# Expert layer with full zero-padded context rows and a 64-column down operand, and a routing search of three bits a round

**Trace summary.** One profiled execution on the slowest core, in us unless ns is written; L12 is line 12 of the kernel. 1 busy time (PEld: TensorE's weight loads), 2 busy tenths in 40 slices (PEclk: granted clock), 3 DMA queues, 4 the chain that ended last, 5 costly groups with the idle time before them and its releaser, 6 DMA issues. The chain is left out here.

```text
span 3038.0 us, 48585 instructions
## 1 busy us (share of the span) xinstructions
PE 2704.5 (89%) x14043; PEld 2168.7 (71%) x14043; DVE 1835.3 (60%) x3350; ACT 1472.2 (48%) x2641; POOL 1252.9 (41%) x1157
## 2 busy tenths in 40 slices
PE   6999697999999999999999979980489999999991
PEld 3899555577868786877787868870368888888880
DVE  2444324777767776777677744338846566565643
ACT  2444112477767776777677732221045444454432
POOL 0333300477767776777677723222011212212214
PEclk8999798799989999999999989985589999999995
DMA  6222300000000000000000033322067677676737
GB/s 201 69 66 71 108 1 24 21 20 21 20 22 20 21 20 22 20 21 20 22 20 21 20 119 112 118 99 56 0 193 205 163 193 194 160 211 173 179 103 271
DMA packets 252641, 259.77 MB, mean 86 GB/s; under 512 B 20848, under 2 KB 214496, under 8 KB 252192
## 3 DMA queue, kind: packets, MB, share of 16 engines
q1 hardware_dynamic: 231344, 207.66, 22.3%
q0 software_dynamic: 10752, 38.05, 6.1%
q10 hardware_dynamic: 10352, 11.81, 1.1%
HBM read 201.59 MB, written 56.07 MB: 85 GB/s over the span
## 5 line engine op out<-in xcount | busy, mean ns | idle before, releaser
L129 POOL TENSOR_TENSOR probT_lo<-probT,probT_hi 128x512 fp32r<-128x512 f32 x640 | 819.1, 1286 | 367.3 <-ACT probT_hi L1283 316.7
L1095 DVE TENSOR_REDUCE chunk_max<-A_ps 128x1 f32<-128x512 f32 x664 | 457.2, 690 | 276.5 <-PE A_ps L1087 253.4
L1280 ACT ACTIVATE probT<-S_ps 128x512 f32<-128x512 f32 x640 | 382.6, 598 | 295.2 <-PE S_ps L1195 260.0
L1339 DVE TENSOR_TENSOR sum_ps<-sum_ps,probT 128x512 f32<-128x512 f32 x608 | 419.6, 690 | 0.4
L1283 ACT CAST probT_hi<-probT 128x512 fp32r<-128x512 f32 x640 | 397.1, 621 | 20.4
L2003 POOL DMA_INDIRECT s_acc<-ys,idx x48 | 86.1, 1794 | 519.2 <-DVE ys L2117 519.2
L1207 PE MATMUL O_ps<-probT_hi,v_hi_lo 128*128 128x512 f32 x640 | 271.5, 424 | 20.7 <-ACT kpeT L1265 17.9
L1087 PE MATMUL A_ps<-k_hi,q_hi 96*128 96x512 f32 x664 | 271.9, 413 | 9.8 <-DVE k_lo L129 7.6
L1193 PE MATMUL S_ps<-q_hi,k_hi 97*128 97x512 f32 x640 | 263.0, 411 | 5.9 <-issue 5.3
L1209 PE MATMUL O_ps<-probT_lo,v_hi_lo 128*128 128x512 f32 x640 | 256.5, 401 | 4.0 <-POOL probT_lo L129 3.8
L1194 PE MATMUL S_ps<-q_lo,k_hi 96*128 96x512 f32 x640 | 258.1, 403 | 0.0
(11 more groups left out here) (341 smaller groups left out, 6159.4 us busy)
## 6 DMA issues: line engine op xcount, KB each, us to landing
w_piece<-in_w_e_gate SPq DMA_DIRECT2D x64, 512.0 KB, 6.2
w_piece<-in_w_e_up SPq DMA_DIRECT2D x64, 512.0 KB, 7.4
w_piece<-in_w_e_down SPq DMA_DIRECT2D x64, 512.0 KB, 6.6
kpeT<-in_w_mod SPq DMA_DIRECT2D x32, 512.0 KB, 4.2
s_rows<-row SPq DMA_DIRECT2D x18, 520.0 KB, 2.9
s_acc<-kpeT SPq DMA_DIRECT2D x18, 512.0 KB, 2.6
z<-s_acc SPq DMA_DIRECT2D x18, 512.0 KB, 7.3
wm<-in_w_mod SPq DMA_DIRECT2D x8, 1024.0 KB, 11.8
```

Of the source, the lines that this page charges most:

```text
L129: return eng.tensor_tensor(lo, src, hi.bitcast(F32), ALU.subtract)
L1095: nc.vector.reduce_max(mx[:, i, c:c + 1], A_ps[s % 2][:], AX.X).then_inc(max_done, 1)
L1280: nc.scalar.activation(prob[s % RING][:], S_ps[s % 2][:], ACT.Exp, scale=SCALE).then_inc(exp_done, 1)
L1339: ins = nc.vector.tensor_tensor(sum_ps[:], sum_ps[:], prob[s % RING][:], ALU.add)
```

**Timings so far.**

| | before |
|---|---|
| median of 3 runs | 3034.62 us |
| lowest, highest | 3034.16, 3034.88 us |
| profiled execution: time, span | 3039.84, 3038.0 us |
| PE (TensorE matmul) busy | 2704.5 us (89%) |
| DVE (VectorE) busy | 1835.3 us (60%) |
| ACT (ScalarE) busy | 1472.2 us (48%) |
| POOL (GpSimd) busy | 1252.9 us (41%) |
| mean granted clock of TensorE | 0.927 |

**Reference program.**

```python
def expert_choice(h, w_router, w_e_gate, w_e_up, w_e_down):
    B, n, _ = h.shape
    cap = CAP_FACTOR * n // N_EXPERTS
    aff = jax.nn.softmax((h @ w_router).astype(jnp.float32), axis=-1)
    g, idx = lax.top_k(aff.transpose(0, 2, 1), cap)
    b_idx = jnp.arange(B)[:, None, None]
    xs = h[b_idx, idx]
    hid = jax.nn.silu(jnp.einsum('becd,edf->becf', xs, w_e_gate)) * jnp.einsum('becd,edf->becf', xs, w_e_up)
    ys = jnp.einsum('becf,efd->becd', hid, w_e_down) * g[..., None].astype(h.dtype)
    return jnp.zeros_like(h).at[b_idx, idx].add(ys)
```

**Patch.** In the experts, the context rows of a gather lie in a tile whose other 96 rows are filled with zeros once, and the transposes take all 128 rows. The high and low parts of the context's hidden values lie side by side, so that one matmul with 64 stationary columns multiplies both by the high weights. Its lower 32 output rows hold the low part's share; ScalarE copies them out of PSUM and VectorE adds them to the upper rows before it scales. In routing, a round tries the seven candidates of three bits at once. TensorE sums the comparisons of all tiles itself, without a reduction on VectorE ahead of it, and a maximum picks the largest candidate that enough tokens reach. Ten rounds are left.

```diff
-        BITS = 30
+        BITS, RADIX_BITS = 30, 3
+        ROUNDS, NJ = BITS // RADIX_BITS, (1 << RADIX_BITS) - 1
+        runs = ((0, 0, CT), (1, CT, CT + LT // 2), (1, CT + LT // 2, NT))
...
-                c.link(nc.vector.tensor_tensor(cand[:], cur[:], bit[:], ALU.bitwise_or))
-                for k, n0, n1 in groups:
-                    ins = nc.vector.tensor_tensor(
-                        ge[:, n0:n1], AFF[:, n0:n1],
-                        cand[:, k].bitcast(F32).unsqueeze(1).to_broadcast([P, n1 - n0, NE]), ALU.is_ge)
-                c.link(ins)
-                    for k, n0, n1 in groups:
-                        ins = nc.vector.tensor_reduce(cnt[:, k], ge[:, n0:n1].rearrange("p n e -> p e n"), AX.X, ALU.add)
-                ins.then_inc(counted, 1)
-                c.link(nc.vector.tensor_scalar(bit[:], bit[:], 1, None, ALU.logical_shift_right))
+                c.link(nc.vector.tensor_tensor(cand[:], inc[:], cur[:].bitcast(U32).unsqueeze(1)
+                                               .to_broadcast([P, NJ, 2, NE]), ALU.bitwise_or))
+                for k, n0, n1 in runs:
+                    shape = [P, NJ, n1 - n0, NE]
+                    nc.vector.tensor_tensor(
+                        ge[:, :, n0:n1], AFF[:, n0:n1].unsqueeze(1).to_broadcast(shape),
+                        cand[:, :, k].bitcast(F32).unsqueeze(2).to_broadcast(shape), ALU.is_ge).then_inc(counted, 1)
+                nc.vector.tensor_copy(keep[:, NJ], cur[:])
+                c.link(nc.vector.tensor_scalar(inc[:], inc[:], RADIX_BITS, None, ALU.logical_shift_right))
                 dve.wait_ge(totalled, b + 1)
                 for k, capacity in ((0, CAP_C), (1, CAP_L)):
-                    ins = nc.vector.scalar_tensor_tensor(keep[:, k], n_ps[:, k * NE:(k + 1) * NE], float(capacity),
-                                                         cand[:, k].bitcast(F32), ALU.is_ge, ALU.mult)
+                    total_k = n_ps[:, k * NJ * NE:(k + 1) * NJ * NE].rearrange("p (j e) -> p j e", j=NJ)
+                    ins = nc.vector.scalar_tensor_tensor(keep[:, 0:NJ, k], total_k, float(capacity),
+                                                         cand[:, :, k].bitcast(F32), ALU.is_ge, ALU.mult)
                 c.link(ins)
-                c.link(nc.vector.tensor_tensor(cur[:].bitcast(F32), cur[:].bitcast(F32), keep[:], ALU.max))
+                c.link(nc.vector.tensor_reduce(cur[:], keep[:].rearrange("p j k e -> p k e j"), AX.X, ALU.max))
...
-                    pe.wait_ge(counted, i * UNROLL + (b + 1))
-                    nc.tensor.matmul(n_ps[:, 0:2 * NE], ones[:], cnt[:].rearrange("p k e -> p (k e)"), start=True,
-                                     stop=True).then_inc(totalled, 1)
+                    for r, (k, n0, n1) in enumerate(runs):
+                        pe.wait_ge(counted, (i * UNROLL + b) * len(runs) + (r + 1))
+                        for n in range(n0, n1):
+                            last = nc.tensor.matmul(n_ps[:, k * NJ * NE:(k + 1) * NJ * NE], ones[:], ge[:, :, n, :],
+                                                    start=(n in (0, CT)), stop=(n in (CT - 1, NT - 1)))
+                    last.then_inc(totalled, 1)
...
-        h_hi, h_lo = sb("hidT_hi", [P, NF, C], F32R), sb("hidT_lo", [P, NF, C], F32R)
+        h_hl = sb("hidT_hi_lo", [P, NF, 2 * C], F32R)
+        h_hi = h_hl[:, :, 0:C]
+        lo_at = lambda c0: C + CAP_C + c0 if c0 < CAP_L else C
+        y_lo = sb("y_ctx_lo", [CAP_C, D])
...
+            for s in two:
+                nc.gpsimd.memset(rows[s][:, 2, :], 0.0).then_inc(rows_zeroed, 1)
+            pool.wait_ge(rows_zeroed, 2)
             gather(0, 0, 0)
...
+                for h in two:
+                    act.wait_ge(y_done, NU * e + NU - 1 + h)
+                    wait_pos(act, y_summed, 2 * e + h - 1)
+                    nc.scalar.copy(y_lo[:, h * HD:(h + 1) * HD], y_ps[h][CAP_C:2 * CAP_C, :]).then_inc(ylo_copied, 1)
...
-                    split_lo(nc.vector, h_lo[:, f, :], hid[f % 2][:], h_hi[:, f, :]).then_inc(hlo_done, 1)
+                    for c0, n in ((0, CAP_L), (CAP_L, CAP_C)):
+                        ins = split_lo(nc.vector, h_hl[:, f, lo_at(c0):lo_at(c0) + n], hid[f % 2][:, c0:c0 + n],
+                                       h_hi[:, f, c0:c0 + n])
+                    ins.then_inc(hlo_done, 1)
...
+                    if n < P:
+                        cols = slice(h * HD, (h + 1) * HD)
+                        dve.wait_ge(ylo_copied, 2 * e + h + 1)
+                        nc.vector.tensor_tensor(y_lo[:, cols], y_ps[h][0:n, :], y_lo[:, cols], ALU.add)\
+                            .then_inc(y_summed, 1)
+                        dve.wait_ge(y_summed, 2 * e + h + 1)
+                        nc.vector.scalar_tensor_tensor(ys[i][0:n, cols], y_lo[:, cols], aff[s][0:n, i:i + 1],
+                                                       gate[0:n, kind, cols], ALU.mult, ALU.mult).then_inc(ys_done, 1)
+                        continue
...
-                    last = nc.tensor.transpose(xT_ps[b][:, c0:c0 + n], rows[s][0:n, i, k * P:(k + 1) * P],
-                                               ident[0:n, 0:n])
+                    last = nc.tensor.transpose(xT_ps[b][:, c0:c0 + P], rows[s][:, i, k * P:(k + 1) * P], ident[:])
...
+                        if n < P:
+                            wide = lambda: nc.tensor.matmul(y_ps[h][0:2 * n, :], h_hl[:, f, c0:c0 + 2 * n], mv_hi,
+                                                            start=(f == 0), stop=(f == NF - 1))
+                            narrow = lambda: nc.tensor.matmul(y_ps[h][0:n, :], h_hi[:, f, c0:c0 + n], mv_lo,
+                                                              start=False, stop=False)
+                            if f < NF - 1:
+                                wide()
+                                narrow()
+                            else:
+                                narrow()
+                                last = wide()
+                            continue
```

More of the change, by code:

```diff
@@ L1673, in routing @@
         pay_f, pay = sb("pay_f", [P, NT, 2]), sb("pay", [P, NT, 2], BF16)
-        bit, cur, cand = (sb(n, [P, 2, NE], U32) for n in ("bit", "cur", "cand"))
-        keep = sb("keep", [P, 2, NE])
-        ge, cnt = sb("reaches", [P, NT, NE], BF16), sb("counts", [P, 2, NE], BF16)
+        inc, cand = sb("digits", [P, NJ, 2, NE], U32), sb("cand", [P, NJ, 2, NE], U32)
+        keep, cur = sb("keep", [P, NJ + 1, 2, NE]), sb("cur", [P, 2, NE])
+        ge = sb("reaches", [P, NJ, NT, NE], BF16)
         mk = sb("above_at", [P, NT, 2, NE], BF16)
@@ L1730, in _ @@
             dve.sem_inc(id_chain, PRIMED)
-            nc.vector.memset(bit[:], 1 << (BITS - 1))
-            Chain(dve, v, 1, 0).link(nc.vector.memset(cur[:], 0))
-            PER = 5
+            for j in range(NJ):
+                nc.vector.memset(inc[:, j], (j + 1) << (BITS - RADIX_BITS))
+            Chain(dve, v, 1, 0).link(nc.vector.memset(cur[:], 0.0))
+            PER = 4
             def narrow(b):
@@ L1738, in narrow @@
                 c.base = b * PER + 1
-                c.link(nc.vector.tensor_tensor(cand[:], cur[:], bit[:], ALU.bitwise_or))
-                for k, n0, n1 in groups:
-                    ins = nc.vector.tensor_tensor(
-                        ge[:, n0:n1], AFF[:, n0:n1],
-                        cand[:, k].bitcast(F32).unsqueeze(1).to_broadcast([P, n1 - n0, NE]), ALU.is_ge)
-                c.link(ins)
-                with nc.allow_low_precision(reason="counts up to 16 are exact in bfloat16"):
-                    for k, n0, n1 in groups:
-                        ins = nc.vector.tensor_reduce(cnt[:, k], ge[:, n0:n1].rearrange("p n e -> p e n"), AX.X, ALU.add)
@@ L1754, in narrow @@
                 c.link(ins)
-                c.link(nc.vector.tensor_tensor(cur[:].bitcast(F32), cur[:].bitcast(F32), keep[:], ALU.max))
-            with dve.Fori(0, BITS // UNROLL) as i:
+                c.link(nc.vector.tensor_reduce(cur[:], keep[:].rearrange("p j k e -> p k e j"), AX.X, ALU.max))
+            with dve.Fori(0, ROUNDS // UNROLL) as i:
                 for b in range(UNROLL):
@@ L1760, in _ @@
             c = Chain(dve, v, 99, 0)
-            c.base = BITS * PER + 1
+            c.base = ROUNDS * PER + 1
             for k, n0, n1 in groups:
-                thr = cur[:, k].bitcast(F32).unsqueeze(1).to_broadcast([P, n1 - n0, NE])
+                thr = cur[:, k].unsqueeze(1).to_broadcast([P, n1 - n0, NE])
                 nc.vector.tensor_tensor(mk[:, n0:n1, 0], AFF[:, n0:n1], thr, ALU.is_gt)
@@ L1835, in _ @@
             pe.wait_ge(setup, 4)
-            with pe.Fori(0, BITS // UNROLL) as i:
+            with pe.Fori(0, ROUNDS // UNROLL) as i:
                 for b in range(UNROLL):
-                    pe.wait_ge(counted, i * UNROLL + (b + 1))
-                    nc.tensor.matmul(n_ps[:, 0:2 * NE], ones[:], cnt[:].rearrange("p k e -> p (k e)"), start=True,
```

(12 more changed lines are left out.)

**Forecast.** It took TensorE's instruction stream to bound the expert stage and the threshold search to lie alone on the path: 29.7 + 17 - 3.5 = 43 us saved, so 2992 us, 8 times in 10 between 2980 and 3005 us.

**Effect.** The kernel now needs 2.5% less time.

The kernel takes 2957.95 us with the change, against 3034.75 us before (medians of 4 runs each). The ratio is 0.9746, with a 95% interval from 0.9721 to 0.9771: some 77 us are gone.

What follows compares the result with a forecast made beforehand.

Steps and rivals of the forecast that it cites:

- The down product: Expert stage, context part: 24 matmuls per expert become 16; 8 fewer in 16 experts at 0.232 us give back 29.7 us.
- The transposes: Expert stage: context-row transposes go from 32 to 128 columns; put at zero, within 6 us either way.
- The search: Routing thresholds: 30 rounds of 2.31 us (69.3 us) become ten of 5.2 us (52 us); 17 us saved.
- The fills of zeros: Two fills ahead of the first gather: a cost of about 2 us.
- The copy and the sum: Behind the last context product: about 1.5 us cost; in other experts done while TensorE continues with the next gate product.
- The prediction's adverse case: Copy and sum delay TensorE in every expert (45 us), transposes cost 6 us, search gains only 6 us: about 3053 us.

**Why the prediction was wrong.**

The prediction had the right sign and found the right stages, but gave 43 us where 77 were measured. The main cause of the measured outcome is TensorE's instruction stream in the expert stage, which lost 57.0 us in two parts: the down product's dropped matmuls (27.4 us alone), and waits at the transposes (28.7 us alone). The second part was put at zero. The search for the routing thresholds, ahead of the experts, gave 23.4 us.

- **The down product.** The step priced 128 matmuls fewer by the distance of their starts, 0.232 us, and not by their duration of 0.4 us: 29.7 us. With this part alone the expert stage fell by 27.4 us, and some 2 us of the difference are a new wait (the last point below). This held.
- **The transposes: the step that failed.** The context rows went from 32 to 128 rows and columns, and the prediction said "I put this at zero, within 6 us either way". It saw that the shape would no longer change and gave that no price. This is most of the 34 us that the forecast lacks. Padding the rows alone took 28.7 us from the expert stage. In the kernel before, a group of six transposes took 1.03 us because its row count changed four times, and TensorE waited at each change; after the change the group takes 0.57 us. The order alone is the proof: with the same six transposes, but the two of 32 rows side by side, so that the row count changes twice, the group took 0.76 us and the stage 17.0 us less. What counts as a change is a matter of class: padded and transposed as 96 rows, the context rows cost as with 128 (718.3 us for the stage against 719.5), as 64 rows they cost as with 32 (750.3 against 748.2). The Trainium skill, "TensorEngine Tiling (Array Packing)", section Key Properties, has a sentence for such a wait, "Changing tiling mode (not just tile) drains the TensorE". In its section Available Configurations the modes have 128, 64 or 32 rows. The traces agree with both: 96 rows behave as no mode of their own, and a change costs 0.11 to 0.14 us. That section lists modes of 128, 64 and 32 columns as well, but from 128 to 64 and to 32 stationary columns, with full rows, the starts stay 0.23 us apart, so no price shows there. That what TensorE waits for is the work in flight is the Trainium skill's account; the traces show the wait and its length.
- **Why it could have been seen.** The prediction read a TensorE that is busy for 60.00 of 60.00 us as one without waits. The row of a matmul hides them: in the kernel before a transpose of 128 rows lasts 0.27 us in the profile, while the next one of 32 rows starts only 0.20 us behind it, and no idle time shows. The load port does not hide them. In the kernel before every load with 32 rows stood behind some 0.17 us of idle time, released by "issue", and the loads of the 128-row transposes beside them behind 0.04 us on average (lines below). The experts have 128 context transposes, each with a change ahead of it and one behind; 120 of them lie in the stretch from the first gate product on. That was the term missing from the sum.
- **The search.** It was priced at 17 us and gave 23.4: from the first candidate to the use of the threshold 91.7 us became 68.2, and with the new search alone 68.5. A round of three bits takes 4.94 us for 5.2, which is 2.6 us over ten rounds. The rest, about 3.6 us, comes from what the prediction left out by pricing every round like one in the middle of the search, 2.31 us in the kernel before and 4.94 after. In the kernel before the search took 91.7 - 69.3 = 22.4 us more than 30 such rounds, after 68.2 - 49.4 = 18.8 us more than ten. Three things are in these. A turn of the loop, after every fifth round, adds 0.5 us, with five such turns before and one after, which makes 1.9 us of the 3.6. The first round waits for constants that GpSimd prepares for the counting matmul, which cost 0.8 us less after. Most of the surplus, some 16 us before and 15 after, are rounds during which GpSimd splits weights, and operations of VectorE then last as long as GpSimd's; this hardly shrank, though the new search has a third of the rounds.
- **The fills of zeros.** They were priced at 2 us. They end at 2179.96 us, and VectorE prepares the first gather's indices only at 2182.71, as it waits for a load of the gate rows, so the fills themselves are hidden. The first gather still starts 6.8 us behind the last reads of the routing, 5.8 before: 0.3 us more until the indices, and 1.0 us in place of 0.3 from the indices to the gather, for which no run shows the reason. The first transposes, now without changes, take 6.9 us until the first gate product in place of 7.7, so that from the routing's last reads to that product both kernels take 21.1 us.
- **The copy and the sum.** The 1.5 us at the end held: the last stretch grew from 66.5 to 68.0 us. The prediction's adverse case, in which they hold TensorE back in each expert for 2.8 us, did not come about: with the new operand alone the stage fell by 27.4 us, and the first gate product of an expert starts 0.23 to 0.24 us behind the last context product, as before. A smaller wait, in no part of the sum, did: the split of the hidden values into parts, now two instructions, holds the first down unit by 0.16 us or more in 12 of the 16 experts, some 2 us in all.

The kernel before, loads of the transposes in 420 us of the expert stage (by shape: busy us, mean ns, then idle time before them):

```profile
L2136 PEld LDWEIGHTS e_xT_ps<-ident,rows 128*128 128x128 f32 x144 | 17.3, 140 | 6.4
L2136 PEld LDWEIGHTS e_xT_ps<-ident,rows 32*128 32x128 f32 x72 | 9.6, 133 | 12.1 <-issue 12.1
```

The kernel before, where VectorE and GpSimd meet at the start of the search; a maximum and an OR of 32 elements, 0.19 us elsewhere, last 2.3 us beside GpSimd's splits, and end as these end:

```profile
2054.90 2.34 POOL L129 TENSOR_TENSOR w_e_gate_lo<-w_piece,w_e_gate_hi 128x1024 fp32r<-128x1024 f32 x1 [2.99 <-ACT w_e_gate_hi L1715]
2054.99 2.30 DVE L1755 TENSOR_TENSOR cur<-cur,keep 128x32 f32<-128x32 f32 x1
...
2057.20 2.35 POOL L129 TENSOR_TENSOR w_e_up_lo<-w_piece,w_e_up_hi 128x1024 fp32r<-128x1024 f32 x1
2057.32 2.27 DVE L1739 TENSOR_TENSOR cand<-cur,bit 128x32 uint32<-128x32 uint32 x1
```

The kernel after, where the fills of zeros end before VectorE is ready:

```profile
2178.10 1.86 POOL L2019 MEMSET rows<- 128x1040 f32 x2 [103.09 <-POOLq L1663]
...
2182.71 0.26 DVE L2091 COPY idx<-slot_row 128x1 uint32<-128x1 uint32 x3 [5.11 <-DMA gate_rows<-s_gates]
2183.95 1.23 POOL L2005 DMA_INDIRECT rows<-s_rows,idx  x1 [3.99 <-DVE idx L2091]
```

**What to carry to other kernels.**

Where TensorE sets the time, price an instruction by the distance between starts, and look at the load port's idle time for each shape: a load that waits on "issue" before one odd shape, every time, is a cost that the busy share hides. The wait has to be taken per load and tested: in the kernel before the 128-row loads of the down product also had 3.2 us of "issue", over 144 loads. Keep one row class through a stream of matmuls and transposes, by padding with zeros, which costs a few streamed columns, or failing that put the odd ones side by side. Each step was worth it here: 28.7 us by padding, 17.0 us by order alone. When many short dependent rounds bound a stage, fewer and wider rounds pay as long as the wider operations stay below the steps that they replace: here one round of 4.94 us stands for three of 2.31 us.

**What the runs showed of the hardware that was not expected.**

- A change between transposes of 128 rows and of 32 or 64 rows cost 0.11 to 0.14 us at a granted clock of 1.00, as the mean of both directions; 96 rows cost nothing against 128 (0.55 to 0.57 us for six transposes). A change of the stationary columns alone, 128, 64 and 32 with full rows, left the starts of the down matmuls 0.23 us apart.
- In a row of full fp32 transposes of 128 by 128 one started every 0.11 us, although each lasts 0.27 us in the profile.
- Operations of VectorE of 32 elements took 2.3 us instead of 0.19 while GpSimd worked on 128x1024 elements. The Trainium skill, "SBUF — State Buffer", section SBUF: two separate sides, tells of a pair of ports that these two engines share and hold for a whole instruction; the equal durations (2.30 and 2.27 us beside 2.34 and 2.35) agree with it, though no run here took GpSimd's work away.
